# A mixture-of-experts stage: gate/up moved ahead of the neighbours' scatter and gather in five of eight expert groups

## What was changed

In the third to the seventh group (k from 2 to 6) `gate_up` of the group itself now stands ahead of `scatter` of the group before and `gather` of the group after; before, only the second group had it so. TensorE first waits for the copied scatter matrix of the group before. In the sixth group the second half of the PLE projection comes ahead of `gate_up`, which waits for its copy. On VectorE the copy of the slots' norm factors (`slot_roots`) comes behind the copies of the gathered tokens in every group.

```diff
                 if k == 0:
                     gate_up(0)
                     gather(1)
-                elif k == 1:
-                    pe.wait_ge(m_STc, 1)
-                    gate_up(1)
-                    scatter(0)
-                    gather(2)
                 else:
-                    scatter(k - 1)
+                    pe.wait_ge(m_STc, k)
                     if k == PLE_QUAD + 1:
                         pe.wait_ge(ple_pc, 1)
                         ple_proj(1)
+                    gate_up(k)
+                    scatter(k - 1)
                     gather(k + 1)
-                    gate_up(k)
                 scatter_matrix(k)
                 act_T(k)
                 down(k)
@@
             for k in range(QUADS - 1):
                 expert_act(k)
-                if k > 1:
-                    slot_roots(k + 1)
                 tokens(k + 1, 0)
                 tokens(k + 1, 1)
-                if k <= 1:
-                    slot_roots(k + 1)
+                slot_roots(k + 1)
                 copy_scatter_matrix(k)
```

## The program it belongs to

```python
comb = jnp.sum(jax.nn.one_hot(expert_id, MOE_EXPERTS) * e_w[..., None], axis=1)
for g in range(MOE_GROUPS):
    sl = slice(g * MOE_EXPERTS_PER_GROUP, (g + 1) * MOE_EXPERTS_PER_GROUP)
    a = jnp.einsum('td,edf->tef', ht, w_gate[sl])
    u = jnp.einsum('td,edf->tef', ht, w_up[sl])
    out = out + jnp.einsum('tef,efd,te->td', jax.nn.silu(a) * u, w_down[sl], comb[:, sl])
```

## The kernel as it stood

| what | before |
|---|---|
| time, median of 3 runs | 678.24 us (677.56 to 678.53) |
| the profiled execution | 680.36 us, its span 678.6 us |
| TensorE busy, share of the span | 626.5 us, 92% |
| granted TensorE clock, mean | 0.977 |
| DMA moved | 167.70 MB |
| DMA rate, 461 to 481 us | 424 and 434 GB/s in two stretches |
| DMA rate, 502 to 637 us | 415 to 440 GB/s in every stretch |
| `gate_up` of the fifth group | starts at 542.25 after 4.31 us idle, the next TensorE row starts at 553.40 after 1.28 us idle |
| second half of the last `down` | starts at 636.71 after 0.54 us idle, waiting for DMA |
| last `down`, first half | starts at 634.24 after 1.42 us idle, waiting for DMA |

### Its profile

One profiled execution on the slowest core, in us unless ns is written; L12 is line 12 of the kernel. 1 busy time (PEld: TensorE's weight loads), 2 busy tenths in 40 slices (PEclk: granted clock), 3 DMA queues, 4 the chain that ended last, 5 costly groups with the idle time before them and its releaser, 6 DMA issues.

```text
span 678.6 us, 8505 instructions
## 1 busy us (share of the span) xinstructions
PE 626.5 (92%) x3582; PEld 429.3 (63%) x3582; DVE 225.5 (33%) x554; ACT 136.2 (20%) x347; POOL 9.7 (1%) x18
## 2 busy tenths in 40 slices
PE   7999999999999999999999999999886679886895
PEld 3688868865678888897888874744432315342344
DVE  2005345444386753544520121660111010101223
ACT  2114223223142215120120002210010001101234
POOL 1000000000000000100000000000000000000000
PEclk9999999999999999999999999999998979989998
DMA  8922353343302306305306999789999999999901
GB/s 345 419 95 93 125 209 164 125 188 125 124 13 113 125 0 246 127 1 241 130 1 274 421 424 422 299 332 426 422 371 426 429 420 433 423 427 419 421 27 62
DMA packets 16454, 167.70 MB, mean 247 GB/s; under 512 B 1824, under 2 KB 2336, under 8 KB 4256
## 3 DMA queue, kind: packets, MB, share of 16 engines
q1 hardware_dynamic: 16416, 167.15, 60.6%
HBM read 166.10 MB, written 1.05 MB: 246 GB/s over the span
## 4 chain that ended last, share of the span: by engine, by line
PE 80%; DMA 14%; DVE 3%; ACT 1%; issue 1%; SPq 0%; DVEq 0%; ACTq 0%
PE ps L605 77%; DMA s_work<-w_expert 7%; DMA s_wslot<-w_expert 6%; PE ps L703 1%; DMA s_wslot<-w_gz 1%; DVE s_work L2107 0%; PE ps L629 0%; ACT s_work L1364 0%; PE ps L1123 0%; ACT s_kv_win L1547 0%; PE ps L621 0%; DVE s_work L2100 0%; ACT L1588 0%; SPq L567 0%; DVE s_work L1679 0%
## 5 line engine op out<-in xcount | busy, mean ns | idle before, releaser
L605 PE MATMUL ps<-s_aux,s_wslot 128*128 128x256 f32 (+1 forms) x1040 | 225.5, 380 | 0.6 <-ACT s_mid L1358 0.6
L605 PEld LDWEIGHTS ps<-s_aux,s_wslot 128*128 128x128 f32 (+1 forms) x1040 | 190.4, 188 | 29.8 <-issue 4.6
L605 PE MATMUL ps<-s_work 128*32 128x512 f32 (+10 forms) x296 | 70.1, 426 | 1.6 <-DVE s_work L1818 0.8
L605 PE MATMUL ps<-s_wslot,s_work 128*32 128x512 f32 (+1 forms) x304 | 64.8, 571 | 0.0
L605 PE MATMUL ps<-s_wslot,s_aux 128*128 128x512 f32 (+1 forms) x192 | 54.0, 435 | 2.4 <-DMA s_wslot<-w_gz 2.3
L2173 DVE SCALAR_TENSOR_TENSOR s_kv_win<-ps,s_small,s_kv_win 128x256 f32<-128x256 f32 x8 | 3.9, 484 | 143.6 <-ACT s_kv_win L1543 143.5
L605 PE MATMUL ps<-s_aux,s_work 128*32 128x512 f32 x80 | 38.3, 632 | 6.9 <-DMA s_work<-w_expert 6.9
L605 PEld LDWEIGHTS ps<-s_wslot,s_aux 128*128 128x128 f32 x192 | 28.8, 191 | 23.1 <-issue 22.9
L605 PE MATMUL ps<-s_mid,s_wslot 128*128 128x256 f32 x192 | 43.3, 380 | 0.0
L605 PE MATMUL ps<-s_mid,s_work 128*32 128x512 f32 x80 | 39.7, 655 | 2.7 <-DMA s_wslot<-w_expert 2.7
L605 PEld LDWEIGHTS ps<-s_mid,s_wslot 128*128 128x128 f32 x192 | 36.3, 190 | 6.5 <-issue 1.8
(11 more groups left out here) (358 smaller groups left out, 654.1 us busy)
## 6 DMA issues: line engine op xcount, KB each, us to landing
s_wslot<-w_expert SPq DMA_DIRECT2D x13, 2048.0 KB, 16.8
s_wslot<-w_g SPq DMA_DIRECT2D x8, 2048.0 KB, 8.6
s_wslot<-w_expert SPq DMA_DIRECT2D x15, 1024.0 KB, 21.6
s_wslot<-w_b SPq DMA_DIRECT2D x4, 2048.0 KB, 8.4
s_work<-w_expert SPq DMA_DIRECT2D x4, 2048.0 KB, 22.8
s_mid<-w_expert SPq DMA_DIRECT2D x4, 2048.0 KB, 18.3
s_aux<-w_expert SPq DMA_DIRECT2D x7, 1024.0 KB, 20.8
s_work<-w_expert SPq DMA_DIRECT2D x6, 1024.0 KB, 17.3
```

Of the source, the lines that this page charges most:

```text
L605: return pe.matmul(out, lhsT, rhs, start=start, stop=stop, skip_group_check=True)
```

## A guess before measuring

The weight stream (DMA at 415 to 440 GB/s) was taken to bound the kernel from about 450 to 637 us. Terms -2.1 (stream), +5.5 (seventh and eighth group) and -1.4 (slack) left 2.0 us: 680.2 us, range 677.8 to 682.2.

## On the chip

Change in run time: +0.29%.

The kernel with the change took 680.35 us (median of 20 runs, 679.42 to 682.58), against 678.54 us for the kernel before (median of 20, 677.18 to 680.74). The ratio is 1.0029, with a 95% interval of 1.002 to 1.0037: the change costs about 1.8 us. The profiled executions, 680.36 us before and 682.58 us after, both lie about 2 us above their medians; their spans, 678.6 and 680.8 us, differ by 2.2 us, much as the medians do.

A forecast was written before the change was run, and what follows sets the result against it.

The forecast's parts named there:

- Gate/up's end to down's end takes 13.0 us: Seventh group: 13.0 us as in the second group's order, instead of 6.1; down ends near 622.8 instead of 616.9.
- Slack behind it of 1.4 us: Behind the eighth gate/up: slack in waits for the last down weights takes off about 0.9 and 0.5 us.
- The third gate/up starts at 480.8: Third group: gate/up can start at 480.8, when the second down ends, not some 8 us later; next weights issued in time.
- Closing the hole: Weight stream, 311 GB/s in 496 to 502 us: filling it, with the slower stretch ahead, lands all later weights 2.1 us earlier.
- The seventh gate/up takes 9.9 us at a lower clock: Seventh group: after some 7 us idle, gate/up takes 9.9 us as in the fifth, against 8.8, ending near 609.8.
- +5.5 (seventh and eighth group): Seventh and eighth groups: 5.5 us lost; eighth gate/up near 627.5 instead of 624.1 although weights land earlier.

## Looking back

### Why the prediction was right, and where its steps missed

The prediction was 680.2 us, slower, within 677.8 to 682.2; measured were 680.35 us, against 678.54 us before. The direction and its cause were right; that the total is within 0.2 us is in part luck, as errors in two steps cancelled.

**The main cause** was named. In the seventh group, scatter of the sixth and gather of the eighth used to run while TensorE waited for the group's weights. In the new order they run after gate/up, between it and the down product, and TensorE's own sequence from the seventh group's weights to the eighth gate/up becomes longer than the last weights need. The numbers that show it: with the seventh group alone put back in the old order the kernel took 678.12 us (ratio to the kernel before 0.9995, 0.9983 to 1.0007); with the seventh group alone in the new order it took 682.55 us (1.0053, 1.0033 to 1.0073). With only the scatter put back ahead of gate/up, 678.42 us (0.9995).

Step by step:

- *Gate/up's end to down's end takes 13.0 us in the new order, where it took 6.1.* Right: 610.4 to 623.4 in the seventh group, 13.0 us, 6.9 us more than before. The seventh down was forecast at 622.8 and ended at 623.4; the eighth gate/up, forecast at 627.5, started at 628.04, without idle, where it had waited 2.59 us for DMA.
- *Slack behind it of 1.4 us.* About right: the eighth gate/up starts 3.9 us later, the part behind the last down 2.2 us later (its first scatter at 640.76 instead of 638.56), so 1.7 us of the delay were absorbed, most of them in the waits for the last down weights.
- *The third gate/up starts at 480.8, when the second down ends.* Wrong as a wait. It started at 482.99, after 4.31 us of idle: the second down had ended at 478.7, and the weights of expert 11 landed last, 17.1 us after their issue at 465.85. In the three other kernels with the third group in the new order it started at 480.2 to 481.0, near the forecast time, but it idled 1.7 to 2.5 us there too. In the profiled execution it still let the next loads go at 491.52, before the queue had run dry, and the hole closed (421 GB/s in 496 to 502 us).
- *Closing the hole brings all weights 2.1 us earlier.* Not so in the pair of traces, and its size is not settled. In the pair the seventh gate/up starts only 0.3 us earlier (601.67 against 601.99, forecast 599.9). The hole did cost the profiled execution of the kernel before 2.1 us of landings, but the execution profiled of the changed kernel, the slowest of its 20, was late before the change acts on the stream: the weights that released the third gate/up landed at 483.0 us, in the five other kernels, whose order is the same up to there, between 480.2 and 481.9. In the two other kernels with the third to sixth groups in the new order the seventh gate/up started at 599.94 (the seventh group in the old order) and 599.78 (only its gather behind gate/up), as forecast. Against the full term stand two things: a hole as large by rate cost another kernel's execution nothing, and the third group alone in the new order, which closes the same hole, gave a ratio of 0.9988 (0.9974 to 1.0003), at most 1.8 us.
- *The seventh gate/up takes 9.9 us at a lower clock, against 8.8 before.* Wrong: it took 8.8 us (601.67 to 610.4, clock 0.82), as before, though TensorE had idled 7.05 us instead of 2.69. With only that group in the new order it idled 10.68 us and took 9.5 us.

So the sum of -2.1 (stream), +5.5 (seventh and eighth group) and -1.4 (slack) was in the pair of traces -0.3, +4.2 and -1.7, which makes 2.2 us. Of the 5.5 us, 1.1 were the lower clock that did not come; without them the term was 4.4. This error and part of the stream's cancelled.

How much the new order of the third to sixth groups gains depends on the seventh. With the seventh group in the old order no gain is measured: their ratio is 0.9983 to 1.0007. With the seventh group in the new order the whole change (680.35 us) is 2.2 us faster by the median than the seventh group alone (682.55 us), near the 2.1 us forecast: five of the latter's six runs took 681.47 us or more, and only four of the 20 of the whole change. The ratios' intervals still meet (1.002 to 1.0037, and 1.0033 to 1.0073), and the two profiled executions, with spans of 680.8 and 680.6 us, don't show the difference. Why it would show only there is left open; a possible reason, not tested, is that TensorE's own sequence sets the end there.

The Trainium skill, "TensorE: Matmul & The Clock Gate", section "HAM oscillation — how this bites in real kernels", states that matmuls after a long wait for DMA start at half clock. The traces agree in part: the fifth gate/up of the kernel before took 9.9 us after 4.31 us of idle, and the seventh took 7.1 us (599.94 to 607.05) in the kernel with this group back in the old order, where scatter and gather kept TensorE busy right up to it. But with only the gather behind gate/up the seventh took 7.0 us after 3.63 us of idle for DMA.

### What to carry to other kernels

Where a stream of weights sets the pace, independent work is free while the engine waits for a landing and delays what depends on the landing by nearly its full length once it stands between the two (here 6.9 us by 7.6 us of matmuls); read for each stage which wait ended last and how much idle there was, and move work behind the landing only up to that slack (here 2.6 us). An order that costs nothing measurable in the middle of a stream (here the third to sixth groups, 0.9983 to 1.0007) can lose in one of the last groups (here the seventh, 1.0053); decide it group by group. That the loads queued behind cover the delay in the middle is argued, not shown. A hole in the bandwidth is an upper bound of what filling it brings: check it against the landings of single loads, from one ahead of the hole to one behind it. And compare traces only with an eye on where the profiled execution lies among its kernel's runs.

### What the runs showed of the hardware

- **A hole by rate isn't a delay by landing.** Two executions lacked 2.1 and 2.0 us of stream near 496 us, and two loads around the hole landed 29.1 and 26.9 us apart; without a hole it was 27.0 us, twice. Argued, not shown: the engines that share a load finish at different times, so some can run dry, which lowers the rate, while the one that sets the landings still has work. The Trainium skill, "DMA: Bandwidth & Descriptors", section "Why a DMA increments its semaphore by 16 and not by 1", states that up to 16 engines take part in a load, finish independently, and that only the last one's count means that all data have landed. No view used here shows the engines one by one.
- **The idle time right before a burst doesn't fix its clock.** Five executions of the seventh gate/up: 8.8 us after 2.69 us of idle (before), 8.8 us after 7.05 (the whole change), 9.5 us after 10.68 (only the seventh group new), but 7.0 us after 3.63 (only the gather behind gate/up) and 7.1 us after 2.39 (only the third group new). In the first the matmuls began at full pace, 0.62 us each, and were at 1.06 us from 603.18 us on, 1.2 us into the burst. The Trainium skill, "TensorE: Matmul & The Clock Gate", section "What's actually happening", states that the slow part at the start of a burst varies from run to run of one kernel. These rows fit that, though they are from different kernels.
